# Making the V terms of U for a whole unit ahead of its chain, with the state product on the full array, in a hybrid RWKV-7 trunk on eight cores

## The diff under test

For each unit, `uv_mm` makes the V terms of all 8 chunks with 8 matmuls into one PSUM bank, and ScalarE copies them into `vu` with two instructions (`uv_evac`). A step of the chain is then one matmul with the state, with 128 columns of weights, into the full height of the bank; U lies in the lower half for odd chunks and in the upper half for even ones, and V in the other half. VectorE adds the product to the V term in place (`u_sum`), where ScalarE copied U before. To lay U on alternating halves, the columns of `wd` get 64 zero columns ahead, and the parts of `kb` change places in every second chunk. Some semaphores are merged to keep their number.

```diff
-            ("vu0", [P, NCH, P]), ("vu1", [P, NCH, P]), ("wd0", [P, NCP, 3, P]))
+            ("vu0", [P, NCH, P]), ("vu1", [P, NCH, P]), ("wd0", [P, CH + NCP * 3 * P]))
...
+        def wd_of(par, cp):
+
+            return wd_[par][:, CH + cp * 3 * P:CH + (cp + 1) * 3 * P]
+
+        def u_weights(par, c):
+
+            o = c // 2 * 3 * P + (c % 2) * P
+            return wd_[par][:, o:o + P]
...
# ScalarE
-            def u_evac(ip, c):
-                act.wait_ge(sem("u_mm"), ip * NCH + c + 1)
-                act.activation(vu[ip % 2][HALVES[1], c, :], ps[HALVES[1], 6, 0:P], ACT.Copy).then_inc(sem("u"), 1)
+            def uv_evac(ip):
+
+                act.wait_ge(sem("uv_mm"), ip + 1)
+                for e in range(2):
+                    own = vu[ip % 2][HALVES[1 - e], :, :].rearrange("p (c e) v -> p c e v", e=2)
+                    act.activation(own[:, :, e, :], ps[HALVES[e], 7, :].rearrange("p (c v) -> p c v", v=P), ACT.Copy).then_inc(sem("uv"), 1)
...
-                    odd = vu[par][HALVES[0], :, :].rearrange("p (c e) v -> p c e v", e=2)
+                    odd = vu[par][HALVES[1], :, :].rearrange("p (c e) v -> p c e v", e=2)
...
-                chain_u(it - 2, 6)
...
-                chain_u(it - 2, 7)
...
                 if not begin:
+                    uv_evac(pi)
                     break
...
                 xr_evac(it, 0, 1)
                 if it == 0:
                     kk_norm(1)
-                chain_u(pi, 0)
+                if end:
+                    uv_evac(pi)
                 if nxt:
                     decays(it + 1)
...
-                    chain_u(pi, lev + 1)
...
# VectorE
+            def u_sum(ip, c):
+
+                half = HALVES[1 - c % 2]
+                dve.wait_ge(sem("uv"), 2 * ip + 2)
+                dve.wait_ge(sem("u_mm"), ip * NCH + c + 1)
+                dve.tensor_tensor(vu[ip % 2][half, c, :], ps[half, 6, 0:P], vu[ip % 2][half, c, :], ALU.add).then_inc(sem("u"), 1)
...
                 if end:
                     missed(1)
+                chain_u(it - 2, 6)
                 if end and nxt:
                     squares_low(it + 1)
...
                 if end:
                     fixed(0)
+                chain_u(it - 2, 7)
...
                 xr_evac(it, 0, 1)
+                chain_u(pi, 0)
                 for lev in range(NLEV):
                     if lev < NLEV - 1:
                         joint(lev + 1, 0)
...
                             dve.tensor_tensor(aro[:, hh, :, :], ps[:, 7, hh * QW:(hh + 1) * QW].rearrange("p (c t) -> p c t", t=CH), bc(con[:, C_UP * P:C_UP * P + CH], QCH), ALU.mult).then_inc(sem("aro"), 1)
+                    chain_u(pi, lev + 1)
...
             for c in range(NCH):
+                u_sum(NU - 1, c)
                 state(NU - 1, c)
...
# GpSimd
-                pool.tensor_tensor(kb[:, :, 0, :], chunks(h["km"]), chunks(h["pinv"]), ALU.mult).then_inc(sem("scaled"), 1)
+                pool.tensor_tensor(fours[:, :, 0::3, :], twos(h["km"]), twos(h["pinv"]), ALU.mult).then_inc(sem("scaled"), 1)
...
# TensorE
-                for hh in range(2):
-                    mm(ps[HALVES[1], 6, HALVES[hh]], wd_[par][:, cp, 1 + hh, t], nat[par][:, cp, 0, HALVES[hh]], start=(hh == 0))
-                mm(ps[HALVES[1], 6, 0:P], wd_[par][:, cp, 0, t], sh[:, c, :], start=False).then_inc(sem("u_mm"), 1)
+                mm(ps[:, 6, 0:P], u_weights(par, c), sh[:, c, :]).then_inc(sem("u_mm"), 1)
+
+            def uv_mm(ip):
+
+                pe.wait_ge(sem("wd"), (ip + 1) * NCP)
+                for cp in range(NCP):
+                    for hh in range(2):
+                        o = (1 + hh) * P
+                        last = mm(ps[:, 7, cp * P + hh * CH:cp * P + (hh + 1) * CH], wd_of(ip % 2, cp)[:, o:o + P], nat[ip % 2][:, cp, 0, HALVES[hh]], start=(cp == 0 and hh == 0))
+                last.then_inc(sem("uv_mm"), 1)
...
+                if end:
+                    pe.wait_ge(sem("nat"), (it + 1) * NCP)
+                    uv_mm(pi)
                 chain_u(pi, 0)
                 for lev in range(NLEV):
                     double(lev, 0)
...
+            pe.wait_ge(sem("ysd"), 1)
+            uv_mm(NU - 1)
             for c in range(NCH):
                 u_mm(NU - 1, c)
```

More of the change, by code:

```diff
@@ L183, in build @@
         nat0, nat1, vu0, vu1, wd0 = row(100, 0, 132, ("nat0", [P, NCP, 4, P]), ("nat1", [P, NCP, 4, P]),
-            ("vu0", [P, NCH, P]), ("vu1", [P, NCH, P]), ("wd0", [P, NCP, 3, P]))
-        sh, aro, Y, G1, G2, mix = row(138, 0, 156, ("sh", [P, NCH + 1, P]), ("aro", [P, 2, QCH, CH]), ("Y", [P, NJ, TOK]),
+            ("vu0", [P, NCH, P]), ("vu1", [P, NCH, P]), ("wd0", [P, CH + NCP * 3 * P]))
+        sh, aro, Y, G1, G2, mix = row(138.5, 0, 155.9375, ("sh", [P, NCH + 1, P]), ("aro", [P, 2, QCH, CH]), ("Y", [P, NJ, TOK]),
             ("G1", [P, NJ, TOK]), ("G2", [P, NJ, TOK]), ("mix", [P, KT, TOK]))
-        wd1 = at("wd1", 132, [P, NCP, 3, P])
+        wd1 = at("wd1", 132, [P, CH + NCP * 3 * P])
         Km, Tr, nat, vu, wd_ = [Km0, Km1], [Tr0, Tr1], [nat0, nat1], [vu0, vu1], [wd0, wd1]
+        def wd_of(par, cp):
[3 more added lines that the diff above has]
+            return wd_[par][:, o:o + P]
         xo = at("xo", 155.9375, [P, KT, TOK])
@@ L421, in _ @@
             act.wait_ge(sem("own_copied"), G_TILE)
-            act.activation(asq[:, :], aqk[:, :], ACT.Square).then_inc(sem("qsq"), 1)
+            act.activation(asq[:, :], aqk[:, :], ACT.Square).then_inc(sem("q_norm"), 1)
             for n in range(4):
@@ L431, in _ @@
             log(asd[:, :], two(4), bias=vec[:, V_EPS:V_EPS + 1], scale=1.0 / HD)
-            act.activation(asd[:, :], asd[:, :], ACT.Exp, scale=-0.5).then_inc(sem("qsd"), 1)
+            act.activation(asd[:, :], asd[:, :], ACT.Exp, scale=-0.5).then_inc(sem("q_norm"), 1)
             kk_norm(0, bank=2)
@@ L473, in ln_rsd @@
                 w = len(range(NJ)[GRP[g]]) * TOK
-                act.wait_ge(sem("yvar_mm"), g + 1)
+                act.wait_ge(sem("ystat_mm"), 2 * g + 2)
                 log(aa[0][:, 0:w], ps[:, 7, 0:w], bias=vec[:, V_LEPS:V_LEPS + 1], scale=1.0 / HD)
@@ L481, in _ @@
                 pi = it - 1
-                def chain_u(ip, c):
-                    if ip >= 0:
-                        u_evac(ip, c)
                 def inverse_turned(g):
@@ L496, in w_evac @@
                     act.wait_ge(sem("wd_mm"), pi * NCP + cp + 1)
-                    act.activation(wd_[pi % 2][:, cp, :, :].rearrange("p a b -> p (a b)"), ps[:, 4 + cp % 2, 0:3 * P], ACT.Copy).then_inc(sem("wd"), 1)
+                    act.activation(wd_of(pi % 2, cp), ps[:, 4 + cp % 2, 0:3 * P], ACT.Copy).then_inc(sem("wd"), 1)
                 def odd_values():
-                    odd = vu[par][HALVES[0], :, :].rearrange("p (c e) v -> p c e v", e=2)
+                    odd = vu[par][HALVES[1], :, :].rearrange("p (c e) v -> p c e v", e=2)
                     act.wait_ge(sem("nat"), (it + 1) * NCP)
@@ L567, in _ @@
                         ln_rsd(0)
[L568 to L572, removed]
+            for n in range(2):
+                act.wait_ge(sem("g2_mm"), n + 1)
+                act.activation(g2b[:, n * HALF:(n + 1) * HALF], ps[:, 4 + n, :], ACT.Copy).then_inc(sem("g2b"), 1)
             y_evac(NJ - 1)
@@ L765, in _ @@
             squares_low(0)
-            dve.wait_ge(sem("qsd"), 1)
+            dve.wait_ge(sem("q_norm"), 2)
             for part, cols, g in ((0, slice(0, 4 * QW), V_QG), (1, slice(4 * QW, 4 * QW + KW), V_KG)):
@@ L833, in ln_centre @@
                 w = len(range(NJ)[GRP[g]]) * TOK
-                dve.wait_ge(sem("ymean_mm"), g + 1)
+                dve.wait_ge(sem("ystat_mm"), 2 * g + 1)
                 dve.scalar_tensor_tensor(out=sg[0][:, 0:w], in0=ps[:, 7, 0:w], scalar=-1.0 / HD, in1=flat(Y, GRP[g]),
@@ L855, in chain_s, with chain_u @@
                         state(ip, c)
+                def chain_u(ip, c):
+                    if ip >= 0:
+                        u_sum(ip, c)
                 def joint(lev, g):
@@ L865, in within @@
                     qs = slice(2 * b, 2 * b + 2)
-                    five = ps[:, b, :].rearrange("p (q e k s) -> p q e k s", q=2, e=2, k=2)
+                    four = ps[:, b, :].rearrange("p (q f s) -> p q f s", q=2, f=4)
                     low = bc(cm(C_LOW), 2).rearrange("p q (e s) -> p q e s", e=2)
@@ L869, in within @@
                     need(dve, "wd_mm", pi * NCP)
-                    step(dve.tensor_tensor(Lm[:, qs, :].rearrange("p q (e s) -> p q e s", e=2), five[:, :, :, 1, :], low, ALU.mult))
-                    dve.tensor_tensor(Km[par][:, qs, :].rearrange("p q (e s) -> p q e s", e=2), five[:, :, :, 0, :], low, ALU.mult)
+                    step(dve.tensor_tensor(Lm[:, qs, :].rearrange("p q (e s) -> p q e s", e=2), four[:, :, 1:3, :], low, ALU.mult))
+                    dve.tensor_tensor(Km[par][:, qs, :].rearrange("p q (e s) -> p q e s", e=2), four[:, :, 0::3, :], low, ALU.mult)
                     done()
```

(19 more changed lines are left out.)

## What the kernel has to compute

```python
def step(state, inp):
    r_t, w_t, k_t, v_t, a_t, b_t = inp
    sa = jnp.einsum('bhvk,bhk->bhv', state, a_t)
    state = (state * w_t[:, :, None, :] + sa[..., None] * b_t[:, :, None, :]
             + v_t[..., None] * k_t[:, :, None, :])
    y_t = jnp.einsum('bhvk,bhk->bhv', state, r_t)
    return state, y_t
...
y = rwkv7_scan(rh, heads(decay), kh, vh, -kk, kk * ah)
```

## Where the time went without the edit

| what | value |
|---|---|
| time, median of 3 runs (range) | 672.55 us (672.22 to 673.61) |
| the profiled execution's own span | 669.1 us on the slowest core; cores 666.3 to 669.1 us |
| granted TensorE clock, median of the cores of each die | 0.935 and 0.935 |
| busy over the span: TensorE, VectorE, ScalarE, GpSimd | 613.0, 458.8, 313.6, 215.9 us |
| the chain stage, 260 to 290 us: TensorE, VectorE, ScalarE, GpSimd | 29.71, 23.61, 19.15, 11.64 us of 30 |
| granted clock from 260 to 290 us | 1.00 |

### Profiler output for the unedited kernel

One profiled execution on the slowest core, in us unless ns is written; L12 is line 12 of the kernel. 1 busy time (PEld: TensorE's weight loads), 2 busy tenths in 40 slices (PEclk: granted clock), 3 DMA queues, 4 the chain that ended last, 5 costly groups with the idle time before them and its releaser, 6 DMA issues.

```text
span 669.1 us, 10767 instructions; the slowest of 8 cores (666.3 to 669.1 us)
## 1 busy us (share of the span) xinstructions
PE 613.0 (92%) x4055; PEld 522.9 (78%) x4055; DVE 458.8 (69%) x858; ACT 313.6 (47%) x595; POOL 215.9 (32%) x163
## 2 busy tenths in 40 slices
PE   0669799999987899999999999999999899999997
PEld 0558578888875778787888778787887799999996
DVE  3499998892578766886678667775552357777775
ACT  4511212122465767486666857483642273333331
POOL 0043542120046443351425343442100043444431
PEclk9959899999997799999999999999999998888887
DMA  8987089955500001000100001000205199999400
GB/s 246 335 288 218 23 227 305 306 208 189 157 1 1 8 1 64 2 9 1 64 1 1 1 1 64 1 1 1 97 1 189 59 306 340 344 338 343 158 1 31
DMA packets 16690, 82.54 MB, mean 123 GB/s; under 512 B 1664, under 2 KB 2432, under 8 KB 13824
## 3 DMA queue, kind: packets, MB, share of 16 engines
q1 hardware_dynamic: 16640, 81.86, 37.5%
HBM read 81.33 MB, written 0.52 MB: 122 GB/s over the span
## 4 chain that ended last, share of the span: by engine, by line
PE 77%; DVE 11%; ACT 3%; DMA 3%; issue 2%; SPq 2%; POOL 1%; DVEq 0%; ACTq 0%
PE ps L1100 73%; DMA adat<-adaw 3%; DVE X L663 3%; PE ps L1182 2%; DVE X L667 2%; PE ps L1372 1%; DVE junk L643 1%; DVE sh L823 1%; SPq L259 1%; SPq L263 1%; POOL wlo L1021 0%; SPq L253 0%; SPq L269 0%; ACT L556 0%; POOL LO L1030 0%
## 5 line engine op out<-in xcount | busy, mean ns | idle before, releaser
L1100 PEld LDWEIGHTS ps<-h,slot 128*128 128x128 f32 x704 | 95.9, 217 | 3.5 <-issue 1.7
L1100 PE MATMUL ps<-h,slot 128*128 128x130 f32 x704 | 96.2, 303 | 1.5 <-DVE h L977 1.5
L1094 POOL TENSOR_TENSOR dlo<-slot,dhi 128x1024 fp32r<-128x1024 f32 x22 | 51.9, 2360 | 133.2 <-ACT dhi L596 133.2
L466 ACT ACTIVATE XR<-ps 128x512 fp32r<-128x512 f32 x144 | 78.9, 597 | 12.8 <-PE ps L1100 10.4
L643 DVE SCALAR_TENSOR_TENSOR junk<-adat,cond 128x1024 f32<-128x1024 f32 x40 | 66.9, 1672 | 14.4 <-DMA adat<-adaw 12.0
L861 DVE TENSOR_TENSOR Pm<-ps,con 128x256 fp32r<-128x256 f32 x80 | 33.7, 423 | 38.7 <-PE ps L1100 37.8
L1073 POOL TENSOR_TENSOR Tr<-Tr,con 128x256 fp32r<-128x256 f32 x32 | 23.3, 727 | 114.4 <-DVE Tr L873 114.4
L823 DVE SCALAR_TENSOR_TENSOR sh<-sh,pend,ps 64x64 f32<-64x64 f32 x128 | 35.7, 279 | 35.0 <-PE ps L1100 32.9
L1100 PE MATMUL ps<-XR,Pm 128*128 128x256 f32 (+1 forms) x320 | 55.8, 298 | 0.0
L1100 PE MATMUL ps<-HI,whi 128*128 128x512 f32 x144 | 46.9, 408 | 5.7 <-POOL LO L1030 5.3
L1005 DVE TENSOR_TENSOR alo<-gu,ahi 128x128 fp32r<-128x128 f32 x22 | 45.5, 2066 | 0.8
(11 more groups left out here) (235 smaller groups left out, 1376.0 us busy)
## 6 DMA issues: line engine op xcount, KB each, us to landing
slot<-wffn SPq DMA_DIRECT2D x22, 1536.0 KB, 21.4
adat<-adaw SPq DMA_DIRECT2D x40, 512.0 KB, 6.5
wring<-wown SPq DMA_DIRECT2D x5, 1024.0 KB, 6.2
wraw<-wpre SPq DMA_DIRECT2D x9, 512.0 KB, 5.7
X<-xF SPq DMA_DIRECT2D x4, 1024.0 KB, 11.9
adas<-adaw SPq DMA_DIRECT2D x8, 512.0 KB, 14.0
wo<-wout SPq DMA_DIRECT2D x4, 1024.0 KB, 5.7
con<-consts SPq DMA_DIRECT2D x1, 736.0 KB, 9.0
```

Source lines behind the costliest of these rows:

```text
L466: act.activation(XR[:, 4 * g + 2 * b:4 * g + 2 * b + 2, :, :].rearrange("p a b c -> p (a b c)"), ps[:, 2 * g + b, :], ACT.Copy).then_inc(s ...
L1094: pool.tensor_tensor(dlo[:, f % 4, :], slots[f % RING][:, 2 * D:], dhi[:, f % 4, :].bitcast(F32), ALU.subtract).then_inc(sem("dlo"), 1)
L1100: return pe.matmul(dst, lhsT, rhs, start=start, stop=stop, skip_group_check=True)
```

## On the chip

Run time went up by 3.9%.

| | before | after |
|---|---|---|
| time, median of 5 runs each (range) | 672.22 us (672.06 to 673.61) | 698.25 us (696.06 to 751.0) |
| ratio, 95% interval | 1 | 1.0394 (1.0355 to 1.0432) |
| span by core in the profiled execution | 666.3 to 669.1 us | 673.0 to 694.3 us |
| first matmul of the FFN's up projection, by core | 533.9 to 536.3 us | 557.2 to 565.2 us |
| granted clock from 240 to 530 us, by core | 1.00 on all | 0.94 to 0.97 |

The change makes the kernel 26 us slower, and the loss is there before the FFN begins. Two lines of the page after: busy time by engine, and the granted clock in 40 slices.

The account below looks back on a forecast made before the run. TensorE was taken to set the pace in the chain stage. Of a likely 12 to 13 us of relief, 8 return as waits and 4.5 us remain: 668.0 us, between 661.0 and 675.0.

Parts of the forecast that it names:

- the copy of the V terms: Before each unit's first sum, ScalarE copies the V terms to SBUF in two pieces: 0.5 us of wait per unit, 4 us.
- the sum behind `kk_unit`: First level of even iterations: the product needing U waits while VectorE works through its queue, about 0.8 us in three iterations.
- all else on VectorE: Elsewhere VectorE has little slack once TensorE is quicker: 2 us of waits.
- steps of the chain: On TensorE, a full-array float32 product makes a step 0.22 us instead of 0.60: 0.38 us less at 64 steps, 24 us.
- the two bounds: V terms of a unit on TensorE, 8 matmuls in 16 passes: 0.9 to 1.8 us, 7 to 14 us in all.
- 10 to 17: Relief of TensorE in us: 24 us from the chain's steps, less 7 to 14 us for the V terms.
- the 12 to 13: Likely relief of TensorE in us, of which 8 return as waits and 4.5 remain.
- The strongest way to the other side: Passes stay 0.11 us, VectorE paces the levels: 10 us relief becomes 16 us waits, about 678 us; chance of slower 0.22.

## Afterwards

### Why the prediction was wrong

**The main cause.** The forecast was 668 us, 4.5 us less than before; the kernel took 698.25 us, 26 us more. The new sum of U on VectorE delayed `keep`, three VectorE operations in each even iteration, by 0.53 us against GpSimd's work. There its `tensor_scalar` fell into a GpSimd multiplication (`khb`) that runs for 1.91 us, and took 1.82 us instead of 0.37. Every sum and state behind it waited, TensorE idled for 2.31 us, and its clock then fell from 2.4 to 1.2 GHz, on the slowest core for about 7 us twice and 3.4 us once. With nothing changed but that GpSimd begins `khb` after `keep`, the kernel took 682.82 us: 0.0228 of the ratio, 15 us of the 26, come back. With TensorE kept busy by ten idle matmuls in the wait, the wait standing, it took 690.07 us: 8.6 us of those are the clock. The length of one even iteration on the slowest core, from the first matmul on `Lm`, with which an iteration begins, to that of the next, shows the parts:

| kernel | from, to (us) | length |
|---|---|---|
| before | 279.40, 316.53 | 37.1 us |
| changed | 280.44, 324.04 | 43.6 us |
| changed, TensorE busy in the wait | 283.42, 323.91 | 40.5 us |
| changed, `khb` behind `keep` | 282.82, 321.47 | 38.7 us |

So 3.1 us are the clock, 1.8 us the wait itself (2.31 less the 0.44 us that stay with `khb` held), and 1.5 us something else. The three even iterations with a chain lose 18 us together.

**The mechanism of the long operation.** In the changed kernel and in the three others that left `khb` where it was and the sums on VectorE, the `tensor_scalar` ended 0.07 to 0.10 us behind `khb` on every core, however late it had begun: 1.82, 1.90, 1.38 and 1.82 us long. Before, and with ScalarE making the copies, it ended 0.07 to 0.10 us behind the GpSimd multiplication ahead of `khb`, and took 0.37 us. With `khb` held, and no GpSimd operation beside it, it took 0.28 us. So it does not share time with GpSimd; it is held until GpSimd is through. The Trainium skill says so in "SBUF — State Buffer", "Who interferes with whom": VectorE and GpSimd have one pair of ports in common, a `tensor_scalar` can need it, and who starts first holds it for its whole instruction. The traces agree where GpSimd started first, with the two ends at most 0.10 us apart; that a `tensor_scalar` that starts first holds GpSimd, no run here shows.

**The step that failed.** The prediction priced three waits: 4 us for the copy of the V terms, 0.8 us in each of three iterations for the sum behind `kk_unit` (VectorE's preparation of the next unit), and 2 us for all else on VectorE. The first two came as priced: 0.43 us in seven units and 0.90 in the last, 3.9 us, and 0.87 us three times. The third failed: the wait behind `keep` alone is three times 2.31, 6.9 us, and five waits of 0.5 us come on top. The prediction took the durations on VectorE from the trace before as fixed and added waits to them. But the delay moved `keep` into `khb`, which no row of before showed as a wait, though both operations and their starts, 0.36 us apart, were in that trace. A shift of 0.53 us, from 0.36 us ahead of `khb` to 0.17 us behind its start, changed the length of an operation fivefold.

**The clock was left out.** Before, the chain stage had a granted clock of 1.00 on all cores, and the prediction reckoned at that level, without a term for what the clock does when TensorE waits. After, the cores stand at 0.94 to 0.97 from 240 to 530 us; on the slowest core a mean of 0.96 over these 290 us is about 12 us of work lost.

**What was sized right, and what of it was lost.** Most steps of the chain take 0.22 us as foreseen. Two in each unit but the last, ahead of a product on 64 rows (`kb`, `ar`), take 0.42 to 0.43 (316.46 to 316.88), where they took 0.60. The V terms take 1.78 us per unit, the upper of the two bounds (0.9 and 1.8). So TensorE is relieved of 50 times 0.38 and 14 times 0.17 less 8 times 1.78, an estimate of 7 us, below the "10 to 17" and the 12 to 13 that were called likely. What was missed too is that a shorter step leaves less work on TensorE to hide the way from the product over the sum to the next product. In plain levels of an odd iteration, where VectorE has no backlog, the weight loads after show it:

```profile
343.81 0.30 PEld L1125 LDWEIGHTS ps<-sh,wd 128*128 128x128 f32 x2
...
345.19 0.30 PEld L1125 LDWEIGHTS ps<-vu,nat 128*128 128x128 f32 x2 [0.17 <-DVE vu L829]
...
346.36 0.30 PEld L1125 LDWEIGHTS ps<-sh,wd 128*128 128x128 f32 x2
...
347.80 0.30 PEld L1125 LDWEIGHTS ps<-vu,nat 128*128 128x128 f32 x2 [0.24 <-DVE vu L829]
...
348.98 0.30 PEld L1125 LDWEIGHTS ps<-sh,wd 128*128 128x128 f32 x2
```

A level takes 2.55 and 2.62 us where it took 2.86 before (334.63 to 337.49), so 0.24 to 0.31 of the 0.38 us arrive; in the shorter last level, without the products for R, it takes 2.55 us (348.98 to 351.53) against 2.22 (340.34 to 342.56), a loss. The kernel in which ScalarE copied the product as before and the V terms were left out of U took 679.18 us, 6 us more than before by the ratio, so even without any sum on VectorE the new order gained nothing.

**The strongest way to the other side** in the prediction named VectorE, with 64 operations more, as the pace of the levels, at 678 us. Its dearer V terms came true, and the engine was right, but the mechanism was not: VectorE's load was not what held TensorE for 2.31 us, since with the same 64 sums and `keep` short that wait is 0.44 us.

**What stays open.** With `khb` held the kernel is still 11 us slower than before. On the slowest core of its trace no iteration with a chain is shorter than before: the first odd one is 3.4 us longer, with the clock at 0.50 from 260 to 265 us; the three even ones are 1.5 to 1.9 us longer, the two other odd ones 0.6 to 0.7 us, and the last unit with its chain, up to the FFN, 1.7 us. That adds up to the 11 us, but the waits behind it (0.43, 0.87, 0.44 us, those in the levels) were not taken away one by one. Nor does a run show why the clock fell in that odd iteration, behind a wait of 0.42 us, on three of the cores and not on the others.

### What to carry to other kernels

A duration read from a trace holds for the neighbours that the operation had in that trace: when a change delays an engine's queue, look at what the delayed operations will run beside, GpSimd's long operations above all. Here an operation had about half a microsecond between two of GpSimd's, and the change used it up. When the pacing engine is TensorE, a wait can cost its own length and then the clock behind it, here more for the second (3.1 us in an even iteration) than for the first (1.8 us). And work taken out of a chain's step is worth its length only as long as enough other work is left to cover the way through the other engines.

### What the runs showed of the hardware

Behind a wait of 2.3 us in an otherwise busy stretch TensorE's clock fell to half on 19 of 24 occasions (three waits on each of eight cores), on the slowest core for about 7 us twice and 3.4 us once; with idle matmuls of zero weights in that place it stayed at 1.00 on all 24. The wait is not the only thing before such a fall: some cores had falls in odd iterations behind waits of 0.4 to 0.5 us.

A float32 `tensor_scalar` of 128x130 took 0.28 us alone on VectorE and up to 1.90 us beside a GpSimd `tensor_tensor`, which it outlasted by 0.07 to 0.10 us each time. In the kernel before it was already held for 0.1 us, by the multiplication ahead.

In the FFN of one execution of the changed kernel the granted clock differs between cores with the same program: first core 1, then core 5 (clock third from the end).

```profile
565.00:660.00 95.00, 95.00 (x635) 91.02 (x634) 65.70 (x119) 36.34 (x69) 41.97 (x18) 0.82 0.90 308
```

```profile
560.00:655.00 95.00, 95.00 (x734) 90.06 (x734) 75.91 (x136) 41.92 (x80) 47.46 (x20) 1.00 0.89 298
```

The matmuls of the up projection go from 561.5 to 684.1 us on core 1 and from 557.2 to 663.0 us on core 5. Before, all cores stood at 0.83 from 536 to 650 us. Four of the eight cores (2 to 5) had 1.00 after; the metric goes by the slowest, so it gained nothing, and no run here looked for the reason.
